# Turning 44 of 64 pairs of attention weights by DMA transposes instead of TensorE transposes

## What was changed

Pairs 0 to 19 are handled as before. For pairs 20 to 63 the scaled weights go to one of four buffers (`pbd`: the two old ones, and two in the place of the turned weights `pts`), and SyncE's DMA queue starts a DMA transpose of the 128x512 bf16 tile into one of four buffers (`ptd`). TensorE multiplies them with the values in slot s+3, one pair at a time, once the transpose has landed; it makes no transposes for these pairs, and ScalarE does not copy them out of PSUM. The scaling of pair s waits until the transpose of pair s-4 has landed. ScalarE takes four pairs' result out of PSUM one slot later than before, and the TensorE group that writes that bank next begins one slot after the group that fills it. VectorE's two small memsets clear the first columns of the two new buffers. The transposes wait for the small stores of keys and values, whose buffers they reuse.

```diff
+        pbd = pbs + [at(KB(143) + i * 1024, [2, 256], BF16) for i in range(2)]
+        ptd = [at(i * 1024, [4, 128], BF16) for i in range(4)]
...
-        NP, S0 = 64, 34
+        NP, S0, SD = 64, 34, 20
...
+            e.wait_ge(st_kvo, 16 * (2 + 2 * NSEQ))
+            for s in range(SD, NP):
+                if s == SD + 2:
+                    e.wait_ge(v_z, 4)
+                e.wait_ge(v_n, 2 * s + 2)
+                if s >= SD + 4:
+                    e.wait_ge(p_o, s - 3)
+                e.dma_start_transpose(out=ptd[s % 4], in_=pbd[s % 4].rearrange("p u k -> p (u k)")).then_inc(a_dt[s % 4], 16)
...
+            def output_dma(s):
+                m, blk, i = att_pair(s)
+                if s % 4 == 0:
+                    e.wait_ge(a_o, s // 4)
+                e.wait_ge(a_dt[s % 4], 16 * ((s - SD) // 4 + 1))
+                c0 = s % 4 * 128
+                for n, (u, kk) in enumerate(((0, 0), (0, 1), (1, 0), (1, 1))):
+                    ins = e.matmul(bank(6)[:, c0:c0 + 128], lhsT=vz[:, blk + kk, i, u, :], rhs=ptd[s % 4][:, 2 * u + kk, :],
+                                   start=(n == 0), stop=(n == 3))
                 ins.then_inc(p_o, 1)
...
-                    if 0 <= s - 2 < NP:
+                    if 0 <= s - 2 < SD:
                         turn(s - 2)
                 else:
-                    if s % 2 == 1 and 0 <= (s - 3) // 2 < NP // 2:
+                    if s % 2 == 1 and 0 <= (s - 3) // 2 < SD // 2:
                         output((s - 3) // 2)
+                    if SD <= s - 3 < NP:
+                        output_dma(s - 3)
...
-                if t % 2 == 0 and s % 2 == 1 and 0 <= (s - 3) // 2 < NP // 2:
+                if t % 2 == 0 and s % 2 == 1 and 0 <= (s - 3) // 2 < SD // 2:
                     turned((s - 3) // 2)
...
-                    if s % 4 == 1 and 0 <= (s - 5) // 4 < NP // 4:
+                    if s % 4 == 1 and 0 <= (s - 5) // 4 < SD // 4:
                         output((s - 5) // 4)
+                    if s % 4 == 2 and SD // 4 <= (s - 6) // 4 < NP // 4:
+                        output((s - 6) // 4)
...
-                if s >= 2:
+                if s >= SD + 4:
+                    e.wait_ge(a_dt[s % 4], 16 * ((s - SD) // 4))
+                elif s >= SD + 2:
+
+                    e.wait_ge(p_o, SD)
+                    e.memset(pbd[s % 4][:, :, 0:1], 0.0).then_inc(v_z, 1)
+                elif s >= 2:
                     e.wait_ge(p_t, s - 1)
+                pb = pbs[s % 2] if s < SD else pbd[s % 4]
```

More of the change, by code:

```diff
@@ L270, in build @@
         p_l, v_t, v_m, a_e, v_r, v_n, p_t, a_p, p_o, a_o = (sem("at_" + n) for n in ("l", "t", "m", "e", "r", "n", "pt", "p", "po", "o"))
+        a_dt = [sem(f"at_dt{i}") for i in range(4)]
         ld_k, ld_v = sem("ld_k"), [sem(f"ld_v{i}") for i in range(NVB)]
@@ L736, in output @@
                                        start=(n == 0), stop=(n == 3))
+                    ins.then_inc(p_o, 1)
+            def output_dma(s):
[7 more added lines that the diff above has]
+                                   start=(n == 0), stop=(n == 3))
                 ins.then_inc(p_o, 1)
@@ L1009, in turned @@
                 if q >= 1:
-                    e.wait_ge(p_o, q)
+                    e.wait_ge(p_o, 2 * q)
                 e.activation(out=pts.rearrange("p b u k t -> p (b u k t)"), in_=bank16(5), func=AF.Identity).then_inc(a_p, 1)
             def output(r):
-                e.wait_ge(p_o, 2 * r + 2)
+                e.wait_ge(p_o, 4 * r + 4)
                 m, b0 = r // 2, r % 2 * 512
@@ L1304, in scaled @@
                 e.wait_ge(v_r, s + 1)
-                if s >= 2:
+                if s >= SD + 4:
[4 more added lines that the diff above has]
+                elif s >= 2:
                     e.wait_ge(p_t, s - 1)
+                pb = pbs[s % 2] if s < SD else pbd[s % 4]
                 for u in range(2):
-                    e.tensor_scalar(out=pbs[s % 2][:, u, 1:256], in0=sbs[s % 3][:, u * 256 + 1:(u + 1) * 256],
+                    e.tensor_scalar(out=pb[:, u, 1:256], in0=sbs[s % 3][:, u * 256 + 1:(u + 1) * 256],
                                     scalar1=stat[:, st + 2 + u:st + 3 + u], scalar2=None, op0=ALU.mult).then_inc(v_n, 1)
@@ L1354, in _ @@
                     conv((t - NQS) // 13, (t - NQS) % 13)
-            e.wait_ge(p_o, NP // 2)
+            e.wait_ge(p_o, NP)
             for n in range(4):
```

## What the kernel has to compute

```python
def window_attend(q, k, v, dist, valid, rel_bias, sinks):
    s = jnp.einsum('...qhgd,...shd->...hgqs', q, k).astype(jnp.float32) * (HEAD_DIM ** -0.5)
    ...
    s = jnp.where(valid, s + bias, -jnp.inf)
    ...
    p = jnp.exp(s - m)
    p = p / (jnp.sum(p, axis=-1, keepdims=True) + jnp.exp(sink - m))
    return jnp.einsum('...hgqs,...shd->...qhgd', p.astype(v.dtype), v)
```

## The kernel as it stood

| | before |
|---|---|
| time, median of 3 runs | 1951.87 us (1949.92 to 1952.86) |
| profiled execution | 1949.52 us, span of the slowest core 1948.0 us (others from 1937.2) |
| TensorE matmul busy | 1904.1 us, 98% of the span |
| VectorE, ScalarE, GpSimd busy | 37%, 19%, 9% |
| chain that ended last | TensorE 93%, DMA 4%, issue 1%, ScalarE 1% |
| stretch 205 to 390 us (185 us) | TensorE busy 182.45, VectorE 143.49, ScalarE 93.45 us; DMA share 0.52; TensorE clock 1.00 |
| stretch 860 to 940 us (existing DMA transposes) | DMA share 1.18 |

### One profiled run, no edit

The page is one execution under the profiler, slowest core; times in us unless marked ns, Lnnn a source line. Parts: engine busy times, 40 slices in busy tenths (PEclk is TensorE's granted clock), DMA queues, the critical chain, the costliest instruction groups (busy, mean ns, idle before and its releaser), DMA issues.

```text
span 1948.0 us, 30747 instructions; the slowest of 8 cores (1937.2 to 1948.0 us)
## 1 busy us (share of the span) xinstructions
PE 1904.1 (98%) x11933; PEld 993.8 (51%) x12128; DVE 728.6 (37%) x1407; ACT 363.2 (19%) x862; POOL 175.4 (9%) x201
## 2 busy tenths in 40 slices
PE   7899999999999999999999999999999999999997
PEld 6655555545555555444554545454545454544443
DVE  5446788622222222134115151515152423333236
ACT  3455455411111111122000001000000000000023
POOL 1221220100000010000000000000000000000000
PEclk9899999999999999999999999999999999999999
DMA  7995534555555594939485353535354453626324
GB/s 157 203 150 63 72 43 68 63 71 66 65 65 66 65 108 66 257 62 146 69 126 76 55 87 44 87 44 87 45 86 58 72 74 57 87 44 91 52 65 163
DMA packets 228888, 166.84 MB, mean 86 GB/s; under 512 B 34245, under 2 KB 213127, under 8 KB 224969
## 3 DMA queue, kind: packets, MB, share of 16 engines
q0 software_dynamic: 200448, 123.74, 48.5%
q1 hardware_dynamic: 28298, 41.11, 7.9%
HBM read 273.75 MB, written 14.03 MB: 148 GB/s over the span
## 4 chain that ended last, share of the span: by engine, by line
PE 93%; DMA 4%; issue 1%; ACT 1%; DVE 0%; DVEq 0%; SPq 0%; ACTq 0%; POOL 0%; POOLq 0%
PE psum L553 79%; PE psum L650 11%; DMA arena<-w_o 2%; DMA arena<-w_in 2%; DMA arena<-x_ext 1%; PE psum L735 1%; PE psum L707 1%; PE psum L724 1%; PE psum L623 0%; ACT arena L1011 0%; DVE arena L1460 0%; ACT arena L923 0%; PE psum L779 0%; PE psum L761 0%; PE psum L771 0%
## 5 line engine op out<-in xcount | busy, mean ns | idle before, releaser
L553 PE MATMUL psum<-arena 128*128 128x512 bf16 (+3 forms) x9331 | 1594.6, 331 | 20.1 <-ACT arena L929 8.7
L553 PEld LDWEIGHTS psum<-arena 128*128 128x128 bf16 x9488 | 816.8, 98 | 795.2 <-issue 14.6
L1427 DVE TENSOR_TENSOR arena<-arena,psum 128x512 bf16<-128x512 f32 (+1 forms) x132 | 73.1, 554 | 590.5 <-PE psum L553 590.5
L1435 DVE TENSOR_TENSOR arena<-arena,psum 128x512 f32<-128x512 f32 x360 | 246.4, 687 | 74.9 <-PE psum L553 74.2
L650 PE MATMUL psum<-arena 128*128 128x512 bf16 x986 | 230.3, 378 | 2.1 <-issue 0.2
L1083 ACT ACTIVATE arena<-psum 128x512 f32<-128x512 f32 (+1 forms) x132 | 64.8, 491 | 895.8 <-PE psum L553 895.7
L650 PEld LDWEIGHTS psum<-arena 128*128 128x128 bf16 x1024 | 95.0, 97 | 98.1
L1369 DVE TENSOR_TENSOR arena<-arena,psum 128x512 f32<-128x512 f32 (+1 forms) x48 | 26.6, 555 | 253.6 <-PE psum L553 253.6
L1056 ACT ACTIVATE arena<-psum 128x512 f32<-128x512 f32 (+1 forms) x96 | 47.1, 490 | 322.0 <-PE psum L553 322.0
L444 POOL DMA_DIRECT2D arena<-w_g x22 | 25.2, 1146 | 699.2 <-PE psum L553 699.2
L444 POOL DMA_DIRECT2D arena<-w_in x38 | 39.5, 1044 | 522.0 <-PE psum L553 333.6
(11 more groups left out here) (137 smaller groups left out, 687.4 us busy)
## 6 DMA issues: line engine op xcount, KB each, us to landing
arena<-w_in POOLq DMA_DIRECT2D x22, 1024.0 KB, 17.6
arena<-w_g POOLq DMA_DIRECT2D x22, 1024.0 KB, 10.1
arena<-w_u POOLq DMA_DIRECT2D x22, 1024.0 KB, 14.3
arena<-w_d POOLq DMA_DIRECT2D x22, 1024.0 KB, 8.3
arena<-x_ext SPq DMA_DIRECT2D x19, 1024.0 KB, 13.0
arena<-w_in POOLq DMA_DIRECT2D x16, 768.0 KB, 10.6
arena<-w_o POOLq DMA_DIRECT2D x8, 1024.0 KB, 36.0
y<-arena SPq DMA_DIRECT2D x8, 1024.0 KB, 3.9
```

Of the source, the lines that this page charges most:

```text
L553: ins = e.matmul(out, lhsT=l, rhs=r, start=(k == 0), stop=(k == last))
L1427: e.tensor_tensor(out=guT[j % 2][:, mi, r0:r0 + w], in0=sgl[it % NSG][:, 0:w], in1=bank((gate_bank[it] + 1) % 8)[:, 0:w], op=ALU.mult).the ...
L1435: e.tensor_tensor(out=hs, in0=hs, in1=bank(down_bank[g]), op=ALU.add).then_inc(v_dn, 1)
```

## A guess before measuring

TensorE was taken to bound the stage from 205 to 390 us; 9.7 us of transposes leaving its list, plus about 1 us of waits for ScalarE, made about 10 us off: 1942 us expected, within 1937 to 1958 us.

## On the chip

New time over old: 1.0037, so close to no change.

The changed kernel took 1958.24 us (median of 8 runs, 1955.36 to 1959.45) against 1951.03 us for the kernel before beside it: a ratio of 1.0037, 95% interval 1.0028 to 1.0046. It is slower, where 1942 us had been forecast. Executions in which one die ran at a clearly lower granted clock are left out of every median and ratio here.

What follows compares the result with a forecast made beforehand.

Steps and rivals of the forecast that it cites:

- What leaves TensorE's list: In the 205 to 390 us stage, four transposes for each of 44 pairs go, 0.22 us per group, giving back 9.7 us.
- the transposes stay hidden: In that stage the DMA transposes, estimated at 3 to 6 us, land within 8.8 us, so TensorE should not wait.
- Time to landing: From a DMA transpose's start to its landing: estimated 3 to 6 us at the stage's DMA share of 0.52.
- The slack: Time between weights scaled by 305.5 us and their use two slots later near 314.3 us: 8.8 us, slots of 4.5 us.
- The way to the other side: Transposes land after some 11 us beside weight loads; TensorE waits 48 us in 44 slots, about 1990 us; slower: chance 0.20.

## Afterwards

### Why the prediction was wrong

The main cause: DMA transposes that start behind a group of weight loads land after up to 7 to 12 us in place of 2.5, TensorE's list has only some 6 to 8 us to spare for them, and each of its waits of 2.85 to 6.2 us was followed by matmuls at a lower granted clock, down to half. With the products two slots later, and the transposes and weight loads as they were, the kernel took 1938.98 us in place of 1958.24, with no wait for a transpose left.

- **What leaves TensorE's list** was put at 44 groups of 0.22 us, 9.7 us, and about 1 us of waits for ScalarE's copies. Right, and a little small: with the late landings taken out of the way by the later product, the stage was 12.2 us shorter than before (287.0 against 299.2), and the kernel 12 us faster (ratio 0.9940, interval 0.9921 to 0.9960). The waits for ScalarE's copies fell from 2.1 to 1.0 us; some 1.4 us of the 12.2 stay without an explanation.
- **That the transposes stay hidden**, so that no new wait enters TensorE's list, was the step that failed: on the eight cores TensorE waited for them 7.4 to 14.0 us. The step rested on two numbers, a time to landing and a slack, and both were off.
- **Time to landing** was estimated at 3 to 6 us from the mean DMA share of the stage, 0.52. No transpose meets that mean. The weight loads come as groups of two of 768 KB, about every 30 us, and fill the DMA engines for some 10 us, with little between them (around one group on core 5 the share went from 0.10 to 0.85, 1.07 and 1.30). Between them a transpose landed in 2.5 us, better than estimated; those that TensorE waited for behind a group took 7 to 12. With these loads cut to an eighth of their bytes (the conv then multiplies with stale weights), no transpose of that stretch on core 5 took over 4.9 us, and no core waited; with the two loads of a group issued 12 to 16 us apart, the longest there was 6.7 us. The loads stood in the trace of the kernel before, in its table of DMA issues, with a median of 10.6 us to landing: `arena<-w_in POOLq DMA_DIRECT2D x16, 768.0 KB, 10.6`.
- **The slack** was put at 8.8 us from one slot of 4.5 us. That slot held work for the sample sequences. A slot without such work takes 3.9 us in the changed kernel, and VectorE's scaling sometimes ends late in its slot: 3.0 to 4.0 us after the logits' start in four of the five pairs waited for behind 230 us on core 5, where 2.5 is the usual figure. These five waits began 6.3 to 7.9 us after their transpose had started (399.26 - 2.42 - 390.51 = 6.3; 248.70 - 0.81 - 241.06 = 6.8; 338.52 - 0.39 - 330.20 = 7.9). So 8 us to landing was already too long.
- **One transpose was late by its own wait.** Pair 22 is the first to use a new buffer, and its transpose waited until pair 23's buffer was cleared too, so on core 5 it started 5 us after its weights were ready and 2.6 us behind the loads. With each waiting for its own buffer, the first wait fell from 4.1 to 6.2 us down to 0.95 to 2.65 us. The runs of that kernel (median 1951.74 us, 1947.54 to 1966.07; ratio 1.0003 to 1.0048) spread too far to say how much of that reached the end. The prediction passed over that wait, though the diff showed it.
- **The clock** was not in the sum at all. Behind the wait of 5.67 us on core 5 the granted clock was 0.50 for some 4.6 us, and the groups behind it took 2.5 us longer than at the upper level (1.7 of it in the first eight matmuls). Behind the waits of 0.81 and 1.13 us no group ran slower. On that core the lower clock took some 6 us behind three waits (2.5, 1.7 and 1.5); with the 13.8 us of waits that is most of the 308.9 - 287.0 = 21.9 us that the late transposes cost there.
- **The way to the other side** was named rightly, landing after some 11 us beside the weight loads, though with a steady wait throughout and 1990 us. What came was the same mechanism in bursts: 6 or 7 pairs of 44 in place of a steady loss.
- **The sum as measured**: 12.2 us off the stage; 11.2 us of waits and 5.8 us for the clock and what slips behind the waits put back, in the mean of the cores, which makes +4.8 us. The slowest core had more than the mean, and the kernel took 7 us more.

How the two kinds of transfer share the engines stays open. The Trainium skill, page "DMA: Bandwidth & Descriptors", section "Queues, rings and completion order", says that each DMA engine takes turns between its queues, one packet at a time; a transpose would then share the engines with the load and not stand behind all of it. The landings grew with the bytes in flight (core 5: 2.5 us between loads, up to 6.7 with single loads of 768 KB, up to 11.2 with two), and no run here tells sharing from standing behind.

### What to carry to other kernels

A transfer that an in-order engine waits for has to be held against the bursts of the other transfers, not against the mean DMA share: look up when the big loads are issued, how long they take to land, and which of the new transfers will start beside them. The slack has to be read from the shortest slot and from the latest moment at which the input is ready. If it falls short, one or two slots more and the buffers for them can be cheap: here, for two turned-weight buffers more and two value buffers fewer, they turned +7 us into -12 us without making one transfer faster.

### What the runs showed of the hardware

- A DMA transpose of 128x512 bf16 from SBUF to SBUF landed in 2.4 to 2.5 us when no load was in flight, and SyncE issued one in 1.2 us.
- Beside two loads of 768 KB the same transpose took up to 11.2 us on core 5, and the 768 KB loads themselves land after 11.0 and 11.7 us (medians of cores 0 and 5).
- On core 5 a single wait of 3.4 us (ending at 371.09 us) was followed by a granted clock of 0.72 over 6 us, one of 5.67 us by 0.50 over 4.6 us, in a stage that otherwise runs at 1.00. What the clock took behind these two waits (1.7 and 2.5 us) came on top of the wait and was about half as long as it.
- Waits of 2 to 3 us went either way: behind 2.42 us on core 5 and 2.15 us on core 3 the matmuls ran slower, behind 2.23 us on core 6 and 2.65 us (core 6, with each transpose waiting for its own buffer) they did not. The length of a wait alone does not tell.
